# Fourteen slots for the pairs' value products, loads one transfer per slot, and sums of two steps ahead of the ones product

### What is the reference?

```python
# single: MLA, q and k of 128 + 64 columns, v of 128
s = einsum('bqhd,bkhd->bhqk', q_nope, k_nope) + einsum('bqhr,bkr->bhqk', q_rope, k_rope)
out_mla = softmax(s * 192**-0.5) @ v_mla
# pair: differential attention, q1, q2, k1, k2 of 128 columns, v of 256
p1 = softmax(q1 @ k1.T * 128**-0.5);  p2 = softmax(q2 @ k2.T * 128**-0.5)
o_diff = (p1 - lam * p2) @ dv
o_diff = rms_norm(o_diff, g_diff_sub, eps=1e-5) * (1 - lambda_init)
x = x + concat(out_mla, o_diff) @ w_out
```

### Which lines change?

The value products of the pair in step s are spread over slots 7 to 15 of step s + 1 and 0 to 4 of step s + 2 (`share`). `values_m`, the single head's products, run up to two slots behind the scores and now stand ahead of the slot's `scores_m`. `VSUM = [0, 1]` makes VectorE add the probabilities of slots 0 and 1 of each block, and the sum goes through the ones product in place of the two. The norm product of the pair (`stat`) uses bank 7 at slot 11 in place of bank 4 at slot 3. VectorE normalises first and takes the results later. Each load is split into its five transfers, in slots 3 to 7 (single) and 8 to 12 (pair), with those of head 1 inside steps 0 and 1, and the first eight weight blocks go from the start of the attention into steps 11 to 14. The mixed input of W_out has a semaphore for each of its four parts. The last two norms of the pairs move behind the first products of W_out.

```diff
 SCALE_D, SCALE_M = 128.0 ** -0.5, 192.0 ** -0.5
-VSUM = []
+VSUM = [0, 1]
 def job_places(k):
...
     return pairs, singles, bf(120, S)
-def load_pair(k, e, h):
+def load_pair(k, e, h, parts=range(5)):
+
     qd, kd, vd = job_places(k)[0]
-    for j in range(2):
-        e.dma_start(out=qd[h % 2][:, j, :], in_=k.QKd[2 * h + j]).then_inc(k.d_ld[h % 2], 16)
-        e.dma_start(out=kd[h % 2][:, j, :], in_=k.QKd[8 + 2 * h + j]).then_inc(k.d_ld[h % 2], 16)
-    e.dma_start(out=vd[h % 2], in_=k.Vd[h]).then_inc(k.d_ld[h % 2], 16)
-
-
...
     v_own = Tick(k.sem("v_own"))
-    k.ex_d, k.ev_m = ex_d, ev_m
+    k.ex_d, k.ev_m, k.lne = ex_d, ev_m, lne
     NS = 16
...
             m.then_inc(sqe, 1)
-        load_single(k, e, 1)
-        load_pair(k, e, 1)
-        feed_first(k, e)
         for g in range(16 * NS):
...
             m, kp = at(g)
-            if j == 1 and s >= 2:
+            if j == 6 and s >= 2:
                 square(s - 2)
-            if kp == 5 and m:
+            if s % 2 == 0 and 3 <= j < 8 and s // 2 + 1 < 8:
+                if j == 3 and s:
+                    e.wait_ge(pv_m, 16 * s)
+                load_single(k, e, s // 2 + 1, [j - 3])
+            if s % 4 == 1 and 8 <= j < 13 and s // 4 + 1 < 4:
+                if j == 8 and s >= 5:
+                    e.wait_ge(pv_d, s - 1)
+                load_pair(k, e, s // 4 + 1, [j - 8])
+            if 11 <= s < 15 and j % 8 == 1:
+                feed(k, e, 2 * (s - 11) + j // 8)
+            if kp == 7 and m:
                 store_m(m - 1)
-            if j == 8 and s >= 2:
+            if j == 14 and s >= 2:
                 store_d(s - 2)
-            if j == 2 and s % 2 == 0 and s >= 2 and s // 2 + 1 < 8:
-                e.wait_ge(pv_m, 16 * s)
-                load_single(k, e, s // 2 + 1)
-            if j == 2 and s % 4 == 1 and s >= 5 and s // 4 + 1 < 4:
-                e.wait_ge(pv_d, s - 1)
-                load_pair(k, e, s // 4 + 1)
         store_m(31)
...
                 e.wait_ge(pv_m, 8 * 28)
+                for x in range(4):
+                    e.wait_ge(s_om[x], 128 if x < 2 else 112)
+                    e.wait_ge(s_od[x], 48)
+                for c in range(3):
+                    load_mixed(k, e, 0, c)
+            if T == 4 * NS - 1:
                 for x in range(2):
-                    e.wait_ge(s_om[x], 128)
                     e.wait_ge(s_od[x], 64)
-                for x in range(2, 4):
-                    e.wait_ge(s_om[x], 112)
-                    e.wait_ge(s_od[x], 48)
-                load_mixed(k, e, 0)
+                load_mixed(k, e, 0, 3)
             e.wait_ge(nd, T + 1)
...
             first = min(x for x in range(8) if x not in VSUM)
+            if kp == first and m_ % 2 and m_ >= 5:
+                e.wait_ge(lne, m_ // 2 - 1)
             for n, t in enumerate(terms):
...
                         e.wait_ge(ev_d, s)
-                        e.wait_ge(lne, s)
                 m = e.matmul(out=bank(4 + dc), lhsT=vd[(s // 4) % 2][:, kc, dc * 128:(dc + 1) * 128], rhs=DT[s % 2][:, kc, :], start=kc == 0, stop=kc == 15)
...
         def stat(s):
+
             e.wait_ge(sqe, s + 1)
             for dc in range(2):
-                m = e.matmul(out=bank(4), lhsT=k.ones, rhs=sqd[:, dc, :], start=dc == 0, stop=dc == 1)
+                m = e.matmul(out=bank(7), lhsT=k.ones, rhs=sqd[:, dc, :], start=dc == 0, stop=dc == 1)
             m.then_inc(ssum, 1)
+
+        def share(s, j):
+
+            x = j - 7 if j >= 7 else j + 9
+            return (s - 1 if j >= 7 else s - 2), 32 * x // 14, 32 * (x + 1) // 14
         for g in range(16 * NS):
             s, j = g // 16, g % 16
-            kp = g % 8
+            m_, kp = at(g)
             scores_d(g)
-            if j == 3 and s >= 2:
+            u, a, b = share(s, j)
+            if not 5 <= j < 7 and u >= 0:
+                values_d(u, a, b)
+            if j == 11 and s >= 2:
+                e.wait_ge(ev_m, m_)
                 stat(s - 2)
-            if j >= 5 and s:
-                values_d(s - 1, 32 * (j - 5) // 11, 32 * (j - 4) // 11)
+            if kp == 3:
+                values_m(g - 3)
+            if kp != 2 and g >= 2:
+                values_m(g - 2)
             scores_m(g)
-            if kp == 0 and g:
-                values_m(g - 1)
-            if kp == 2:
-                values_m(g - 2)
-            if kp >= 2:
-                values_m(g - 1)
+        values_m(16 * NS - 2)
         values_m(16 * NS - 1)
-        stat(NS - 2)
-        return lambda: values_d(NS - 1, 0, 32), lambda: stat(NS - 1)
+        values_d(NS - 2, share(NS, 0)[1], 32)
+        return lambda: values_d(NS - 1, 0, 32), stat
     def on_scalar(e):
...
             e.wait_ge(ssum, s + 1)
-            e.activation(out=lnd, in_=bank(4), func=AF.Ln, bias=sm[:, EPS5:EPS5 + 1], scale=1.0 / 256).then_inc(lne, 1)
-            e.wait_ge(lne, s + 1)
             if s:
                 e.wait_ge(fin_d, s)
+            e.activation(out=lnd, in_=bank(7), func=AF.Ln, bias=sm[:, EPS5:EPS5 + 1], scale=1.0 / 256).then_inc(lne, 1)
+            e.wait_ge(lne, s + 1)
             e.activation(out=rsd, in_=lnd, func=AF.Exp, scale=-0.5).then_inc(rse, 1)
...
             s, j = g // 16, g % 16
+            if j == 12 and s >= 2:
+                norm(s - 2)
             T, x, half = 4 * s + j // 4, (j // 2) % 2, j % 2
...
             e.activation(out=E[2 * (T % 3) + x][:, half * 1024:(half + 1) * 1024], in_=k.psA[:, 0:1024], func=AF.Exp, scale=SCALE_D, accum_out=acc[:, T % 3, c:c + 1]).then_inc(ex_d, 1)
-            if j == 4 and s >= 2:
-                norm(s - 2)
             e.wait_ge(sc_m, g + 1)
...
             e.activation(out=PT[g % 6], in_=k.psA[:, 1024:2048], func=AF.Exp, scale=SCALE_M).then_inc(ex_m, 1)
-        norm(NS - 2)
-        return lambda: norm(NS - 1)
+        return norm
     def on_vector(e):
...
             m_, kp = at(g)
-            if kp and kp - 1 in VSUM:
-                vsum(m_, kp - 1)
-            if j == 0 and s >= 2:
-                take_d(s - 2)
-            if kp == 0 and m_:
-                take_m(m_ - 1)
             if j % 4 == 0 and g:
...
             if kp == 2 and m_:
+                take_m(m_ - 1)
+            if kp and kp - 1 in VSUM:
+                vsum(m_, kp - 1)
+            if j == 5 and s >= 2:
+                take_d(s - 2)
+            if j == 13 and s >= 2:
+                finish_d(s - 2)
+            if kp == 6 and m_:
                 finish_m(m_ - 1)
-            if j == 6 and s >= 2:
-                finish_d(s - 2)
         normalise(4 * NS - 1)
         take_m(31)
+        take_d(NS - 2)
         finish_m(31)
-        take_d(NS - 2)
-        finish_d(NS - 2)
-        return lambda: take_d(NS - 1), lambda: finish_d(NS - 1)
+        return take_d, finish_d
     return on_gpsimd, on_sync, on_tensor, on_scalar, on_vector
...
                     e.wait_ge(f_rs, 2)
-                else:
-                    e.wait_ge(k.ev_m, 32)
+                elif t:
+                    e.wait_ge(k.lne, 16)
             e.wait_ge(w_sq, 32 * p + j + 1)
...
         for p in range(2):
-            e.wait_ge(mix_ld, 64 * (p + 1))
             if p == 0:
...
                 if p == 0 and i == 2:
+                    e.wait_ge(k.ev_m, 32)
+                    pair_stat(14)
                     last_values()
                 if p == 0 and i == 4:
-                    last_stat()
+                    e.wait_ge(k.lne, 15)
+                    pair_stat(15)
                 if p == 0 and i == 16:
...
                 for c in range(16):
+                    if i == 0 and c % 4 == 0:
+                        e.wait_ge(mix_ld[c // 4], 16 * (p + 1))
                     m = e.matmul(out=bank(i % 4), lhsT=place(("wo", p, n))[:, c, :], rhs=H[:, c, tsl(t)], start=c == 0, stop=c == 15)
...
                 if p == 0:
-                    if i == 1:
-                        last_norm()
+                    if i in (1, 3):
+                        pair_norm(14 + i // 2)
                     if i == 8:
...
                 e.wait_ge(xc_ld[n % 2], 16 * (8 * p + n // 2 + 1))
-                if p == 0 and i == 0:
-                    last_take()
                 e.tensor_tensor(out=X1[:, n, tsl(t)], in0=bank(i % 4), in1=XC[n % 2][:, tsl(t)], op=ALU.add).then_inc(w_x1, 1)
                 if p == 0 and i == 1:
-                    last_finish()
+                    pair_finish(14)
+                    pair_take(15)
+                if p == 0 and i == 3:
+                    pair_finish(15)
                 if p == 0 and i == 15:
...
```

More of the change, by code:

```diff
@@ L681, in job_places, with load_single @@
     return pairs, singles, bf(120, S)
-def load_pair(k, e, h):
+def load_pair(k, e, h, parts=range(5)):
     qd, kd, vd = job_places(k)[0]
-    for j in range(2):
-        e.dma_start(out=qd[h % 2][:, j, :], in_=k.QKd[2 * h + j]).then_inc(k.d_ld[h % 2], 16)
-        e.dma_start(out=kd[h % 2][:, j, :], in_=k.QKd[8 + 2 * h + j]).then_inc(k.d_ld[h % 2], 16)
```

(41 more changed lines are left out.)

### Where does the old version spend its time?

One profiled execution on the slowest core, in us unless ns is written; L12 is line 12 of the kernel. 1 busy time (PEld: TensorE's weight loads), 2 busy tenths in 40 slices (PEclk: granted clock), 3 DMA queues, 4 the chain that ended last, 5 costly groups with the idle time before them and its releaser, 6 DMA issues.

```text
span 3764.8 us, 44104 instructions; the slowest of 8 cores (3727.8 to 3764.8 us)
## 1 busy us (share of the span) xinstructions
PE 3482.2 (92%) x15693; PEld 1510.9 (40%) x16008; DVE 1285.9 (34%) x1712; ACT 1042.5 (28%) x1543; POOL 451.5 (12%) x643
## 2 busy tenths in 40 slices
PE   6999996887888898989999999999989999999996
PEld 2344442322332233534444444444434444444443
DVE  3575422454544463133233331001133333331002
ACT  4401114665755674351000000001351000000000
POOL 1133311111101101120000000000020000000000
PEclk9999998998987899999999999999999999999998
DMA  8345456446344336755444446665556555555443
GB/s 145 57 106 110 94 140 134 76 72 107 66 87 66 63 62 160 161 125 109 75 79 79 79 73 146 133 125 122 137 130 137 101 104 108 107 94 152 77 77 109
DMA packets 291065, 393.90 MB, mean 105 GB/s; under 512 B 176675, under 2 KB 204323, under 8 KB 290084
## 3 DMA queue, kind: packets, MB, share of 16 engines
q0 software_dynamic: 73520, 233.40, 34.7%
q1 hardware_dynamic: 217334, 157.67, 16.4%
HBM read 474.35 MB, written 78.14 MB: 147 GB/s over the span
## 4 chain that ended last, share of the span: by engine, by line
PE 74%; DMA 5%; DVE 2%; ACT 1%; issue 1%; POOL 0%; another core or an unknown queue 0%; DVEq 0%; ACTq 0%; SPq 0%; POOLq 0%
PE psA L1451 16%; PE psB L1436 8%; PE psA L1436 8%; PE psA L1429 8%; PE psB L1429 8%; PE psA L1384 6%; DMA arena<-arena 5%; PE psB L879 3%; PE psB L864 3%; PE psA L845 3%; PE psB L867 3%; PE psA L831 2%; PE psA L848 2%; PE psA L1362 1%; PE psA L1315 1%
## 5 line engine op out<-in xcount | busy, mean ns | idle before, releaser
L1451 PE MATMUL psA<-arena 128*128 128x512 bf16 x2761 | 614.2, 379 | 3.0
L1075 POOL DMA_DIRECT2D arena<-wst x328 | 173.9, 536 | 1981.1 <-PE psA L1451 517.0
L1451 PEld LDWEIGHTS psA<-arena 128*128 128x128 bf16 x2816 | 275.5, 98 | 332.3
L1436 PE MATMUL psB<-arena 128*128 128x512 bf16 x1381 | 316.3, 379 | 1.5
L1436 PE MATMUL psA<-arena 128*128 128x512 bf16 x1380 | 316.3, 379 | 1.5
L1429 PE MATMUL psA<-arena 128*128 128x512 bf16 x1380 | 316.1, 379 | 1.4
L1429 PE MATMUL psB<-arena 128*128 128x512 bf16 x1378 | 316.0, 379 | 1.5
L933 ACT ACTIVATE arena<-psA 128x1024 bf16<-128x1024 f32 x256 | 261.7, 1022 | 166.5 <-PE psA L848 164.7
L924 ACT ACTIVATE arena<-psA 128x1024 bf16<-128x1024 f32 x256 | 261.9, 1023 | 133.1 <-PE psA L831 109.9
L1660 DVE TENSOR_TENSOR arena<-psA,arena 128x512 f32<-128x512 f32 x64 | 44.2, 691 | 574.5 <-PE psA L1451 565.7
L879 PE MATMUL psB<-arena 128*128 128x512 bf16 x506 | 144.1, 396 | 99.1 <-DMA arena<-arena 98.7
(11 more groups left out here) (165 smaller groups left out, 3657.3 us busy)
## 6 DMA issues: line engine op xcount, KB each, us to landing
arena<-wst POOLq DMA_DIRECT2D x296, 512.0 KB, 6.1
arena<-s_x SPq DMA_DIRECT2D x48, 512.0 KB, 6.7
arena<-pst POOLq DMA_DIRECT2D x36, 512.0 KB, 7.4
arena<-xt SPq DMA_DIRECT2D x32, 512.0 KB, 6.0
s_x<-arena SPq DMA_DIRECT2D x64, 256.0 KB, 2.3
y<-arena SPq DMA_DIRECT2D x32, 512.0 KB, 3.9
arena<-wst POOLq DMA_DIRECT2D x32, 384.0 KB, 5.4
arena<-xp POOLq DMA_DIRECT2D x16, 512.0 KB, 51.3
```

Source lines behind the costliest of these rows:

```text
L1075: e.dma_start(out=ring_place(k, i)[:, 0:n, :], in_=k.wst[k.stream.block(name), :, 0:n, :]).then_inc(k.w_ld[i % RING], 16)
L1436: m = e.matmul(out=bank(b + 1), lhsT=place(("u", p, f))[:, c, :], rhs=H[:, c, tsl(t)], start=c == 0, stop=c == 15)
L1451: m = e.matmul(out=bank(i % 4), lhsT=place(("d", p, n, f // 16))[:, f % 16, :], rhs=act(f)[:, tsl(t)], start=f == 0, stop=f == NFC - 1)
```

### How fast was the old version?

| what | value |
|---|---|
| time, median of 3 runs | 3748.24 us (3745.97 to 3749.47) |
| the profiled execution's own time | 3766.62 us |
| its span on the slowest core (core 2) | 3764.8 us |
| spans of the 8 cores | 3727.8 to 3764.8 us |
| TensorE matmul busy, whole span | 3482.2 us (92%) |
| VectorE, ScalarE, GpSimd busy | 1285.9, 1042.5, 451.5 us |
| stretch 622 to 1478 us (attention): TensorE busy | 701.44 of 856 us, granted clock 0.89 |
| the same stretch: VectorE, ScalarE busy | 413.28, 533.42 us |

### What did the forecast say?

The prediction took TensorE, stopped by DMA engines, to bound the attention stage. It summed 100 (waits) + 12 (start) + 7 (end) + 14 (sums) + 15 (slots) - 10 (pair loads) = 138 us, so about 3610 us, range 3575 to 3665 us.

### Faster or slower?

Change in run time: -4.1%.

The changed kernel takes 0.9589 of the time of the one before (95% interval 0.9573 to 0.9605): about 3594 us against 3748 us, 154 us less. (Runs in which one die ran at a lower granted clock are left out on both sides.) The forecast was 3610 us.

The account below looks back on a forecast made before the run.

Parts of the forecast that it names:

- What bounds the stage: Attention stage: TensorE is the limit, but stopped by the DMA engines; its value products waited 98.7 us for the transposed block.
- About 100 us for these waits: Pair value products (L879): nearly the whole excess goes, 98.7 us of waits and some 4 us of the clock's return.
- The clock's return: TensorE's granted clock, 0.50 during the waits for transposes: its return to full clock would give some 4 us.
- About 12 us at the start: Start of attention: with 3 MB of pair loads and 8 weight transfers moved off, about 12 of 19.9 us go.
- About 7 us at the end: Normalisation product of step 14, at the end of attention: about 7 of 10.5 us of waiting go.
- 14 us for the sums: Sums for steps 0 and 1: two ones products of 0.22 us net off each of 32 blocks, 14 us.
- 15 us for evenly filled slots: Slots of the attention steps: filling them evenly saves perhaps 15 us more.
- 10 us given back for transposes behind the pairs' loads: Slot 8 of the attention steps: transposes now meet the pair loads there, costing about 10 us.
- The way to the other side, about 3765 us: Transposes still meet loads, ScalarE stops in most of 16 steps, new waits some 8 us a step; chance of slower 0.04.

### Why the time came out at 3594 us, inside the range, for partly another reason

The forecast was 3610 us, with a range of 3575 to 3665 us. The main cause is the order in which two kinds of DMA are issued. In the kernel before, GpSimd issued the next head's loads a few microseconds before the SP queue issued the transpose of the step's last block. The transpose landed after 19.3 us in place of 4.3 us, and the value products waited for it: 98.7 us in 8 waits on the slowest core, 85 to 98 us on the others. With the old kernel's bursts of loads only held back until the transpose was out, and nothing else changed, the time fell from 3747 to 3648 us. The changed kernel has the same order. Its transpose goes out 4.3 us earlier in the step, as VectorE now normalises ahead of its copies, and its first load 2.3 us later, as GpSimd waits for value products of the single head that now run later. So the transpose is 1.8 us ahead of the first load, where it was 4.8 us behind.

Point by point:

- **What bounds the stage: right.** The forecast named TensorE, stopped by transposes that meet the loads' burst. Those waits are gone, and TensorE is busy 96% of the span where it was 92%.
- **About 100 us for these waits: the size right, the reason mostly wrong.** The forecast read loads and transpose as issued at the same moment, left the transposes stuck beside the loads, and made up for the delay in three ways: the products start two slots (5.6 us) later, the transpose leaves 2.6 us earlier, and only half of the load's bytes are near it. That step failed. In the changed kernel the transpose isn't slow any more: it lands in 4.3 us, or 6.4 us in one of the six steps, because it stands ahead of the loads. The later slots weren't needed: with the products back in slots 5 to 15, the changed kernel had a single wait of 0.6 us for a DMA. Nor was the spread: with the old bursts of 2 MB put back, it had none in its loop. Half the bytes ahead helped, but not enough: with the new placement of the loads alone, the old kernel kept six waits of together 67.6 us, against 86.1 us for the same six before; the other two of the eight, 12.7 us behind the pairs' loads, went as these were moved to a later slot. If 5.6 and 2.6 us are taken off each of these six (13.8, 11.1, 7.5, 9.2, 15.4 and 10.7 us), about 19 us are left. This estimate says that the forecast's own reasons would have removed most of the wait but not nearly all of it; that all of it went was luck as far as the forecast goes. The clock's return was put at 4 us. On core 5, whose clock fell to 0.50 only around its waits, the eight steps with loads took 94 us more than 8 x 44.65 us, with 85 us of waits, so it was nearer 9 us.
- **About 12 us at the start: too small.** With only the first head's next loads and the eight weight blocks put back ahead of the attention, the changed kernel took 3619 us, 25 us more. The forecast kept part of the 19.9 us wait for loads that stayed at the start; none of it stayed. It is the same cause once more: the first transpose, behind these loads, landed after 36.7 us in the kernel before, and after 6.5 us in the changed one. The 25 us are those of the new kernel, whose ScalarE then waited 26.1 us; in the old one it waited 20.7 us.
- **About 7 us at the end: right.** The wait for the squares of the pair's norm went from 10.5 to 2.0 us.
- **14 us for the sums: right.** Without them a step takes 0.85 us longer, 14 us in all, and the fastest execution took 16 us more.
- **15 us for evenly filled slots: too large.** Eleven slots in place of fourteen cost 0.4 us a step by the traces, 6.4 us; the two times differ by 9 to 11 us, with intervals that overlap slightly.
- **10 us given back for transposes behind the pairs' loads: didn't come.** The slowest transpose of the changed kernel took 11.5 us, behind such loads, and nobody waited for it.
- **The way to the other side, about 3765 us: a sum that doesn't come out.** New waits of 8 us in each of 16 steps are 128 us. With the 100 us gone unearned and the other terms kept, that makes about 3840 us.
- **A cost that the forecast left out.** The first ones product of every other block now waits for ScalarE to read bank 7, 0.9 us in each of 14 steps, 13.1 us in all.

The forecast total of 138 us is near the measured 154 us in part because its errors cancel: the start and the pairs' loads were 13 and 10 us too pessimistic, the slots some 4 to 9 us too optimistic.

The measured terms are 99 + 25 + 8.5 + 14 + 6.5 = 153 us, and the kernel gained 154 us. So close an agreement is partly chance. The terms were measured partly in the old kernel and partly in the new one. The start was dearer in the new one. The last two make 20.5 us, while a step without loads became only 1.05 us shorter (44.65 to 43.60), 17 us in 16 steps.

Three things weren't tried: VectorE's order alone in the old kernel, the lag of the single head's products alone, and bursts forced ahead of the transpose in the new kernel. By the issue times, as an estimate, neither of the first two alone puts the transpose ahead of the first load: 4.3 us earlier leaves it 0.5 us behind, and loads 2.3 us later leave it 2.5 us behind. What so small a lateness would cost is open.

The Trainium skill, DMA: Bandwidth & Descriptors, section Queues, rings and completion order, says that each DMA engine takes its queues in turn, a packet at a time. This case's traces agree as far as they reach: the transposes' queue moves small packets (6240 packets for 1.57 MB, 252 bytes each, against 1664 for 2.63 MB, 1581 bytes, on the queue of the loads, between 1005 and 1060 us of the kernel before). One of them took 137 ns of an engine beside the loads and 21 ns alone, and the transpose landed after all five loads. That the engines take turns in this way no run here shows.

### What carries over to other kernels?

When a DMA that somebody waits for shares the engines with bulk loads that nobody needs soon, look at the order of issue first: hold the loads back by a semaphore until the urgent transfer is out. Here a wait for three more value products, ahead of the bursts in the old kernel, brought 99 us, where the whole change brought 154. The delay doesn't vanish by this; it moves to the next transfer behind the burst, so that one must have time to spare. A loop that assigns transfers to slots doesn't pace them; the issuing engine runs ahead to its next real wait, so read the issue times from the timeline and not from the program's text.

### What did the runs show of the hardware?

- A 128 x 2048 transpose within SBUF lands in 4.2 us at best and 4.3 us in the median, in the kernel before. Issued 2.9 to 3.6 us ahead of a single head's loads it still took 4.2 us in all six steps that have them (the old kernel with its bursts held back). In the variants of the changed kernel it was 4.3 to 5.7 us when issued 1.8 us ahead, and 5.7 to 8.9 us when issued 0.9 to 1.5 us ahead.
- Issued 4.4 to 5.2 us after the first of a single head's loads (2 MB, all ahead of it) it took 18.1 to 21.4 us on the slowest cores. With 1 MB ahead and the rest some 5 us behind it was 12.2 to 20.7 us. Behind the pairs' loads, which are 3 MB, it was less: 11.0 and 11.8 us when issued 5.6 us after the first of them in the kernel before. So bytes alone don't set the delay; what does wasn't tested. The row of the second of these:

```profile
arena<-arena SPq DMA_TRANSPOSE x1, 11.8
```

- At the start, behind the first heads' loads and eight weight blocks, a transpose took 36.7 us in the kernel before.
- In the profiled execution of the kernel before, core 2 had a granted clock of 0.81 from 1198 to 1250 us, where TensorE was busy 49.95 of 52 us; that step took 51.85 us against 44.65 us at full clock. Cores 2 and 3 had such a level between about 1103 and 1263 us, broken by one stretch of 0.50; cores 0, 1 and 4 to 7 didn't. In the profiled execution of the changed kernel no core had one, and all were within 7.3 us of one another. The level is neither 0.50 nor 1.00, and these traces don't show what set it. The Trainium skill, TensorE: Matmul & The Clock Gate, Part 1, tells of a current limiter that takes a whole die to 13/16 of the clock (0.8125) once three of its cores run dense matmuls. The level agrees. That it takes the whole die does not, as cores 0 and 1 showed only 1.00 and 0.50 while cores 2 and 3 had 0.81, and the changed kernel, which is denser, wasn't held to it in its profiled execution.
